# Sample states taken in pairs of sequences, the third tile's input loaded into its own place, and four weight loads held behind the first tile

### What is the reference?

```python
def step(s, qkv):                       # retention, layer 0; for a sample the one chunk is its 8 tokens
    qc, kc, vc = qkv
    scores = jnp.einsum('bihd,bjhd->bhij', qc, kc) * intra[None]
    o = jnp.einsum('bhij,bjhe->bihe', scores, vc)
    o = o + jnp.einsum('bihd,bhde->bihe', qc, s) * q_decay[None, :, :, None]
    s = s * chunk_decay[None, :, None, None] + jnp.einsum(
        'bjhd,bjhe->bhde', kc * k_decay[None, :, :, None], vc)
    return s, o

xp = xp + yp                            # yp: the mixer's output
xp = xp + swiglu(rms_norm(xp, norm_ffn[layer]), ffn_w1[layer], ffn_w3[layer], ffn_w2[layer])
```

### What does the change do?

Four parts. (1) The units of a state are put in another order: a pair is the same half of sequence j and of sequence j + 8, whose queries lie in different 32-row groups of the output; the two query matmuls of a pair are issued one behind the other when both casts are there, and then the first update, the second one a step later. (2) The input of tile 2 is loaded into `XE`, a place in the arena that `uT` uses later, once layer 0 of tile 1 is done, and the first norm of tile 2 reads it there; `xT[0]` is still loaded as before, for the residual. (3) The first weight unit for the mixers is loaded at once, and the next four wait until the whole input of tile 0 has landed. (4) The negated sinks and the ones beside the values move from the start to the first attention. The order of the norms and every string of `ORDER` change with it.

```diff
 ORDER = {
     "pe": (
...
     "pool": (
...
 }
-NORMS = [("m0", 0), ("m0", S), ("m0", 1), ("f0", 0), 0, ("m1", 0), ("f0", 1), 1, ("m1", 1), ("f1", 0), 2, ("fin", 0), ("m0", 2),
-         ("f1", 1), 3, ("fin", 1), ("m0", 3), ("f0", 2), 4, ("m1", 2), ("f0", 3), ("f0", S), 5, ("m1", 3), ("m1", S),
+NORMS = [("m0", 0), ("m0", S), ("m0", 1), ("f0", 0), 0, ("f0", 1), ("m1", 0), 1, ("m1", 1), ("f1", 0), 2, ("m0", 2), ("f1", 1), ("fin", 0),
+         3, ("fin", 1), ("m0", 3), ("f0", 2), 4, ("m1", 2), ("f0", 3), ("f0", S), 5, ("m1", 3), ("m1", S),
...
+        XE = arL[:, UT_AT:UT_AT + 2 * KC * TT].bitcast(F32).rearrange("p (k t) -> p k t", k=KC)
...
+        def state_unit(n):
+            j, a, w = n % (NB * 2) // 4, n // 2 % 2, n % 2
+            return n // (NB * 2), j + 8 * w, a
...
+        def x_of(it):
+            return XE if it == ("m0", 2) else xof(it[1], it[0] != "m0" or it[1] != S)
+
         def x_ready(it, kc):
             n_, t = it
+            if it == ("m0", 2):
+                return xed[kc], 2
...
             for n in range(NU):
-                h, b, a = n // (NB * 2), n // 2 % NB, n % 2
-                g, r = b // 4, b % 4
-                rows = slice(32 * g, 32 * g + 32)
+                h, b, a = state_unit(n)
...
-                q.wait_ge(cas, n)
-                e.matmul(o[rows, :], G1["Qz"][:, a, r, rows], G1["S0h"][:, n % 2, :], start=False, stop=r == 3 and a == 1)
+                if n % 2 == 0:
+                    q.wait_ge(cas, n + 1)
+                    for m in (n, n + 1):
+                        _, b, a = state_unit(m)
+                        r, rows = b % 4, slice(b // 4 * 32, b // 4 * 32 + 32)
+                        e.matmul(o[rows, :], G1["Qz"][:, a, r, rows], G1["S0h"][:, m % 2, :], start=False, stop=r == 3 and a == 1)
+                    h, b, a = state_unit(n)
+                r, rows = b % 4, slice(b // 4 * 32, b // 4 * 32 + 32)
                 bk = bank_of(q, GR, ("pk", n), g_free)
                 e.matmul(bk[:, :], G1["KZ"][rows, r, a * 128:(a + 1) * 128], gq[rows, 512:1024], start=True, stop=True).then_inc(*g_full(("pk", n)))
                 yield
...
                 for dm in range(8):
                     q.wait_ge(p_full, ("wo", t, dm))
+                    if t == 2:
+                        q.wait_ge(x0d[0][dm], 2)
...
         def dve_core(q):
             e = q.e
-            q.wait_ge(spd, 0)
-            e.tensor_scalar(out=nsk[:, :], in0=sp[:, SP_SINK:SP_SINK + 20], scalar1=-1.0, scalar2=None, op0=ALU.mult, op1=ALU.bypass).then_inc(*nsd(0))
-            for i in range(5):
-                e.memset(v1[:, i, :, 64:66], 1.0).then_inc(*vod(i))
-            yield
...
             def attention(t):
                 s_ = t == 3
+                if t == 0:
+                    q.wait_ge(spd, 0)
...
+                elif which == "L" and k > 0:
+                    q.wait_ge(x0d[0][KC - 1], 0)
                 elif which == "F":
                     q.wait_ge(pev, ("g", 0, 0, 0))
...
+            q.wait_ge(xw, (1, 7))
+            for kc in range(KC):
+                e.dma_start(out=XE[:, kc, :], in_=xin_p[kc][:, 2 * TT:3 * TT]).then_inc(*xed[kc](2))
+                yield
             for kc in range(KC):
                 x_load(2, kc)
                 yield
```

More of the change, by code:

```diff
@@ L28 @@
 WSLOT = 2048
+UT_AT = 13312
 NEG = -1e30
@@ L37 @@
     "pe": (
[22 rows of a table removed]
[22 rows of a table added]
     ),
     "act": (
[14 rows of a table removed]
[14 rows of a table added]
     ),
     "dve": (
[22 rows of a table removed]
[22 rows of a table added]
     ),
     "pool": (
-        "X2 L9 F5 L20 G3 L3 G3 F2 G1 F5 G1 F1 G1 F27 L2 G1 L3 G2 L2 G2 L1 G2 L1 G34 F1 G2 F3 G2 F1 G6 F2 G2 F2 G2 F2 G2 F2 G1 F5 G1 F2 G2 F3 G2 F1 G2 F3 G2 F2 "
-        "G2 F3 G2 F2 G2 F3 G2 F2 G2 F1 G171 X2 "
+        "X2 L9 F5 L20 G3 L3 G4 F1 G1 F1 G2 F2 G1 F1 G1 F2 G2 F3 G1 F1 G1 F2 G2 F3 G2 F3 G2 F2 G2 F3 G2 F2 G1 F1 G1 F2 G2 F3 G2 F2 G2 F1 G4 L2 G2 L3 G4 L1 G2 "
+        "L1 G2 L1 G2 L1 G28 F1 G1 F1 G1 F3 G6 F2 G2 F2 G2 F3 G2 F2 G2 F3 G2 F2 G2 F3 G2 F2 G2 F3 G2 F2 G2 F3 G2 F2 G2 F3 G2 F3 G145 X2 "
     ),
     "sp": (
[4 rows of a table removed]
[4 rows of a table added]
     ),
@@ L435, in build_program @@
                           ("s1", [2, NS], F32)])
+        assert A0["uT"].offset == UT_AT
         def kvg(t, h):
@@ L691, in build_program @@
         ysd = [sig(f"st_y{kc}", list(T4), 16) for kc in range(8)]
+        xed = [sig(f"ld_xe{kc}", [2], 16) for kc in range(8)]
         rpd, rps = sig("ld_rope", list(T4), 16), sig("ld_ropes", [0], 16)
@@ L1433, in act_ffn @@
                     n_ = NS if it[1] == S else TT
-                    x = xof(it[1], it[0] != "m0" or it[1] != S)
+                    x = x_of(it)
                     for kc in range(KC):
@@ L1672, in attention @@
                 s_ = t == 3
+                if t == 0:
+                    q.wait_ge(spd, 0)
+                    e.tensor_scalar(out=nsk[:, :], in0=sp[:, SP_SINK:SP_SINK + 20], scalar1=-1.0, scalar2=None, op0=ALU.mult, op1=ALU.bypass).then_inc(*nsd(0))
+                    for i in range(5):
+                        e.memset(v1[:, i, :, 64:66], 1.0).then_inc(*vod(i))
+                    yield
                 if s_:
@@ L1807, in dve_ffn @@
                     late = it[0] != "m0"
-                    x = xof(it[1], late)
+                    x = x_of(it)
                     dst = x if it[0] == "fin" else hof(it[1], late)
```

### What does the profiler show before the change?

One profiled execution on the slowest core, in us unless ns is written; L12 is line 12 of the kernel. 1 busy time (PEld: TensorE's weight loads), 2 busy tenths in 40 slices (PEclk: granted clock), 3 DMA queues, 4 the chain that ended last, 5 costly groups with the idle time before them and its releaser, 6 DMA issues.

```text
span 2180.5 us, 38474 instructions; the slowest of 8 cores (2167.8 to 2180.5 us)
## 1 busy us (share of the span) xinstructions
PE 1969.0 (90%) x11836; PEld 972.7 (45%) x12058; DVE 1159.2 (53%) x2947; ACT 770.3 (35%) x1480; POOL 206.3 (9%) x385
## 2 busy tenths in 40 slices
PE   1778799999999998949999899999999989997996
PEld 1334344444444444324444344444555545454554
DVE  2565446654466566437664656664466544666223
ACT  1234324342345355133443433444145324552111
POOL 0100010010111111111111110111000000000000
PEclk9899899999999999969999999999999989998998
DMA  7887797989755799985466675666442332332332
GB/s 171 169 203 183 165 225 202 209 192 233 216 187 166 214 202 221 226 264 193 162 218 200 214 228 161 217 214 198 160 129 95 106 107 83 119 107 95 106 120 95
DMA packets 127492, 380.27 MB, mean 174 GB/s; under 512 B 19744, under 2 KB 21792, under 8 KB 127264
## 3 DMA queue, kind: packets, MB, share of 16 engines
q1 hardware_dynamic: 84976, 253.00, 35.3%
q0 software_dynamic: 42320, 124.80, 27.2%
HBM read 332.78 MB, written 104.60 MB: 201 GB/s over the span
## 4 chain that ended last, share of the span: by engine, by line
PE 77%; DMA 9%; DVE 7%; issue 5%; ACT 1%; SPq 1%; POOL 0%; DVEq 0%; ACTq 0%; POOLq 0%
PE pb L831 36%; PE pb L1196 12%; PE pb L882 9%; PE pb L893 5%; DMA srs<-arG 5%; DVE hT L1842 2%; PE pb L1222 1%; PE pb L1224 1%; DMA sp<-spar 1%; DMA arG<-st_in 1%; PE pb L1036 1%; PE pb L936 1%; PE pb L924 1%; PE pb L1161 1%; PE pb L1021 1%
## 5 line engine op out<-in xcount | busy, mean ns | idle before, releaser
L831 PE MATMUL pb<-hT,wf 128*128 128x512 bf16 x2729 | 635.3, 380 | 10.8 <-DVE arF L1861 2.6
L831 PEld LDWEIGHTS pb<-hT,wf 128*128 128x128 bf16 x2816 | 266.1, 98 | 311.9 <-issue 23.4
L1196 PE MATMUL pb<-arF,wf 128*128 128x512 bf16 x1363 | 317.1, 379 | 9.9 <-DMA wf<-wt 6.4
L882 PE MATMUL pb<-wl,hT 128*128 128x512 bf16 x1003 | 239.7, 385 | 3.7 <-DVE arL L1552 1.0
L831 PE MATMUL pb<-hT,wl 128*128 128x512 bf16 x777 | 195.4, 399 | 8.6 <-DVE xT L1782 3.0
L1196 PEld LDWEIGHTS pb<-arF,wf 128*128 128x128 bf16 x1408 | 132.4, 98 | 157.6 <-issue 13.4
L1440 ACT ACTIVATE sq<-xT 128x512 bf16<-128x512 f32 x160 | 94.6, 624 | 237.9 <-PE pb L1153 125.4
L1873 DVE TENSOR_TENSOR xT<-pb,xT 128x512 f32<-128x512 f32 x128 | 88.4, 691 | 161.2 <-PE pb L1196 152.7
L882 PEld LDWEIGHTS pb<-wl,hT 128*128 128x128 bf16 x1024 | 97.4, 99 | 116.6 <-issue 15.5
L1365 ACT ACTIVATE arL<-pb,arL 128x256 bf16<-128x256 f32 (+1 forms) x256 | 98.5, 470 | 131.6 <-DVE arL L1700 129.0
L1868 DVE TENSOR_TENSOR arF<-arF,pb 128x512 bf16<-128x512 f32 x88 | 60.3, 685 | 123.7 <-PE pb L831 119.0
(11 more groups left out here) (194 smaller groups left out, 2393.9 us busy)
## 6 DMA issues: line engine op xcount, KB each, us to landing
wl<-wbd SPq DMA_DIRECT2D x123, 512.0 KB, 5.2
wf<-wbd SPq DMA_DIRECT2D x120, 512.0 KB, 4.2
wf<-wbd SPq DMA_DIRECT2D x96, 352.0 KB, 3.5
arG<-st_in POOLq DMA_DIRECT2D x128, 256.0 KB, 4.3
srs<-arG POOLq DMA_DIRECT2D x128, 256.0 KB, 4.2
wl<-wt POOLq DMA_DIRECT2D x41, 512.0 KB, 8.9
wbd<-wl SPq DMA_DIRECT2D x41, 512.0 KB, 9.7
wf<-wt POOLq DMA_DIRECT2D x40, 512.0 KB, 10.8
```

The source lines that it names most:

```text
L831: ins = e.matmul(bk[:, :n], unit[:, kc, cols], h[:, kc, :n], start=kc == 0, stop=kc == KC - 1)
L882: ins = e.matmul(bk[:, :], src[:, kc, c0:c0 + 128], unit[:, kc % 4, :], start=kc == 0, stop=kc == KC - 1)
L1196: ins = e.matmul(bk[:, :], unit[:, f, :], AFF["aT"][:, f, :], start=f == 0, stop=f == FH - 1)
```

### How long did it take before?

| what | value |
|---|---|
| time, median of 3 runs | 2185.57 us (2181.06 to 2492.2) |
| time of the profiled execution | 2181.5 us |
| its span on the slowest core | 2180.5 us (cores 2167.8 to 2180.5 us) |
| mean granted TensorE clock of that core | 0.962 |
| TensorE matmul busy | 1969.0 us, 90% |
| VectorE / ScalarE / GpSimd busy | 1159.2 / 770.3 / 206.3 us |
| chain that ended last | TensorE 77%, DMA 9%, VectorE 7%, issue 5% |
| of the chain: stores of states / loads of states | 5% / 1% |
| 0 to 55 us | TensorE busy 10.75 us, DMA share 0.72, 169 GB/s |
| 55 to 110 us | TensorE busy 42.27 us, DMA share 0.88, clock 0.85 |
| 330 to 495 us | TensorE busy 54.7 of each 55 us, clock 1.00 |
| 935 to 990 us | TensorE busy 28.70 us, DMA share 0.77, clock 0.63 |

### What was predicted before the run?

TensorE was taken to set the pace from about 275 us, waiting for data before that and at 935 to 990 us. 13 + 6 + 10 - 5 = 24 us off 2185 gave about 2161 us, between 2132 and 2192.

### Did it help?

Run time went down by 1.4%.

| | before | after |
|---|---|---|
| ratio of the times, 95% interval | 1 | 0.9861 (0.9842 to 0.9879) |
| runs behind the ratio | 2181.06, 2181.88, 2185.57 us | 2151.65, 2152.89 us |
| profiled span on the slowest core | 2180.5 us | 2151.9 us |
| TensorE matmul busy 0 to 275 us | 182.4 us | 202.4 us |
| first state query | 282.0 us | 258.8 us |

The kernel became faster by 1.4%, that is 2183.7 x 0.0139 = 30 us. The raw medians (2183.7 and 2191.0 us) don't show it, because two of the four runs after the change and one of the four before fell into a state in which the four cores of one die ran at a lower clock; the ratio leaves those out.

A forecast was written before the change was run, and what follows sets the result against it.

The forecast's parts named there:

- the largest term: The state queries issued in pairs: 64 second queries should become cheaper, counted as 13 us.
- the start: First 60 us, where TensorE waits 23.1 us for squares: holding back four weight units lands the input sooner, 6 us gained.
- the pairs less their wait: State queries: 13 us gained by 64 cheaper second queries, less 5 us charged for needing two states at once.
- the third tile's 10 us: Gap at 935 to 990 us: early input and earlier norm remove waits for squares and give TensorE projections, 10 us gained.
- the same bytes must still come before the projections can run: Start: reason for counting 6 us, not 15, with the DMA share already 0.72 to 0.88 there.
- the bounds of 6 and 20: State queries: the saving over 64 pairs runs from 64 x 0.1 = 6 us to 64 x 0.32 = 20 us.
- The pair's wait: State units: a pair needs two states at once with three buffers, and loads already wait for stores; 5 us charged.
- the strongest way to a slower kernel: Stretch bound by state traffic: some 5 us more wait in each of ten pairs loses 50 us, giving about 2206 us.

### Why was the prediction right, and where its terms were off?

The forecast was a gain of 24 us, within 2%; measured were 30 us (ratio 0.9861, interval 0.9842 to 0.9879). The direction and the size held, but the largest term was put in the wrong place. The term that fell short was the start, 6 us where 14 were measured; the pairs less their wait (13 - 5 = 8 us) brought 5 to 11, and the third tile's 10 us brought 7 to 11.

**The main cause is the start.** With four of the first five weight units held until the first tile's input has landed, and nothing else changed, the kernel before went from 2184.2 to 2170.1 us (ratio 0.9933, interval 0.9912 to 0.9955). With the hold taken out of the changed kernel on the same chip, the ratio to before rose from 0.9856 to 0.9918, which is 14 us. The two agree, so about 14 of the 30 us come from it. The prediction had 6 us for it. The step that failed was "the same bytes must still come before the projections can run", with the DMA share of 0.72 to 0.88 as its reason. The first projection needs the input, the parameters behind it and one weight unit, and not the other four. The load of the parameters (chain of work: start us, us, what) and the first projection (timeline of TensorE), in the kernel before and in the changed kernel:

```profile
9.46 29.59 DMA sp<-spar
...
46.35 0.59 PE L831 MATMUL pb<-hT,wl 128*128 128x512 bf16 x1
```

```profile
7.89 16.76 DMA sp<-spar
...
31.89 5.49 PE L847 MATMUL pb<-hT,wl 128*128 128x512 bf16 x16
```

The parameters, near the end of the line and needed by the first norm, land 16.8 us after their issue and not 29.6, that is at 24.7 us and not at 39.1. The first projection follows 7.2 to 7.3 us after them in both kernels, at 31.9 us and not at 46.4. The weight units that were held back, issued at 20.4 us, cost TensorE one wait of 3.1 us in the first 275 us. The busy share of the DMA engines was read as a bound, though the question was which bytes the first matmul waits for; nor was 0.72 in the first 55 us a ceiling, since it is 0.85 there in the changed kernel. Whether the parameters at the head of their queue, ahead of the input, would have done as much was not run. The page DMA: Bandwidth & Descriptors of the Trainium skill, section Queues, rings and completion order, says that each DMA engine takes turns between the queues that have work, packet by packet. The landing times agree, 16.8 against 29.6 us: the input and the parameters come through one queue and the weights through another, and with four weight units fewer in flight the first queue's loads come in sooner.

**The queries run side by side, as forecast.** The forecast left it open whether the second query of a pair costs 0.22 us or nearly nothing; it costs nearly nothing. The update starts 0.32 us after the first of the two, as it did behind a single query; with both queries in the same 32 columns, and still adjacent, it starts 0.54 us after. So the different columns are the cause and not the adjacency (different columns also mean different rows of the output, which no run tells apart). The page TensorEngine Tiling (Array Packing) of the Trainium skill, section Key Properties, says that different tiles of the array can load weights and multiply in parallel; the trace agrees, 0.32 against 0.54 us. The forecast counted 13 us between the bounds of 6 and 20; putting both into the same columns cost 9 us on the same chip (ratio 0.9898 against 0.9856). Taking the pairs apart, each query issued right before its own update, put 20 us of work back on TensorE (1988.3 us busy against 1968.5), but the kernel took only 5 us longer by the ratios (0.9883 against 0.9861), 11 by the medians.

**The pair's wait came, and the rest of the change hid it.** The forecast charged 5 us because a pair needs two states at once, and the strongest way to a slower kernel, 50 us lost, rested on that. All TensorE waits of queries for a cast in the whole run were 19.6 us in ten waits before, and 9.0 us in nine after, which looks like a gain. But with the pairs taken apart in the changed kernel they are 0.9 us, so that the pairing itself costs about 8 us of waiting, and it is the other parts that took the old waits away. From 935 to 990 us, in the gap, TensorE runs six state queries in place of eight.

**The third tile was right in the gap and blind to what the new order gave back elsewhere.** The forecast took 10 us for closing the gap near 950 us. From 900 to 1020 us TensorE was busy 88.2 us before and 102.3 after, and the clock rose from 0.83 to 0.91 (window, its length, busy times of TensorE, its weight loads, VectorE, ScalarE and GpSimd, the clock, the DMA share, GB/s; before, then after):

```profile
900.00:1020.00 120.00, 88.20 (x441) 39.55 (x448) 55.53 (x112) 35.04 (x59) 24.26 (x45) 0.83 0.77 215
```

```profile
900.00:1020.00 120.00, 102.28 (x532) 46.07 (x531) 67.02 (x152) 36.59 (x62) 16.73 (x31) 0.91 0.83 222
```

Within the new order the early load is worth much more than that. With the input loaded late and the norm moved behind the first tile's last norm, the kernel is no faster than before (ratio 1.0024), and with the input loaded early but the norm still there it is at 0.9939. So the load is worth 19 us and the norm's place, with the steps that go with it, 18 us. But these 37 us, the start's 14 and the queries' 9 are twice the 30 us that were gained. The parts therefore do not add up from the kernel before: the late input stalls the new order more than it stalled the old one (69.5 us busy from 900 to 1020 us, where the old order had 88.2), and the new order loses time elsewhere. TensorE's busy time shows it, 275 to 600 us and 600 to 1000 us, in the old order with the hold alone and then in the changed kernel (columns as above; both traces have all matmuls):

```profile
275.00:600.00 325.00, 319.66 (x1693) 150.44 (x1692) 172.03 (x435) 110.39 (x199) 34.84 (x66) 0.99 0.85 210
600.00:1000.00 400.00, 354.31 (x2146) 164.17 (x2145) 213.89 (x473) 158.57 (x313) 68.17 (x127) 0.94 0.78 207
```

```profile
275.00:600.00 325.00, 302.43 (x1498) 136.84 (x1499) 162.62 (x403) 103.44 (x173) 48.17 (x90) 0.97 0.91 222
600.00:1000.00 400.00, 371.62 (x2360) 174.81 (x2358) 229.28 (x529) 170.62 (x347) 61.96 (x115) 0.97 0.81 206
```

The 17 us of idle time that the changed kernel saves in the later stretch it has lost in the earlier one. The place is the end of the second tile's retention, from 440 to 570 us, in the kernel before, in the old order with the hold alone, and in the changed kernel:

```profile
440.00:570.00 130.00, 126.51 (x661) 59.93 (x672) 63.90 (x160) 41.58 (x69) 14.90 (x28) 0.99 0.90 216
```

```profile
440.00:570.00 130.00, 127.59 (x660) 59.09 (x658) 60.01 (x138) 36.50 (x60) 15.18 (x29) 0.99 0.88 211
```

```profile
440.00:570.00 130.00, 111.04 (x572) 51.15 (x571) 63.50 (x166) 38.58 (x65) 17.77 (x33) 0.93 0.85 210
```

TensorE does 15 us less there in the new order, and its clock falls to 0.93. Its waits from 480 to 560 us name the chain of two norms that come there and of the retention (changed kernel); before, its waits for norms there were 2.3 us:

```profile
PE pb L1177 <- DVE nst L1856: 6.5, 2, 3.9
PE pb L1169 <- ACT sq L1460: 3.9, 7, 1.6
PE pb L959 <- DVE arL L1659: 2.3, 2, 1.7
```

The change swaps these two norms: before, the first tile's norm ahead of its attention came first, and the second tile's norm ahead of its SwiGLU block after it. The timelines show what that takes away. Before, 5.3 us of the mixer's output projection stand between the squares of the first norm and its last step, and 4.6 us of attention projections between the two norms' last steps; in the changed kernel the second tile's norm needs that output projection and comes behind it, nothing stands in either place, and TensorE waits 2.6 and 3.9 us for the two last steps. That is how the timelines read; no run swapped the two norms back.

What is left of the third tile's part, against the kernel before and net of what the new order gives back, is 30 - 14 - 9 = 7 us. A second way to it is the changed kernel with the pairs taken apart (ratio 0.9883), which has the hold, the early input and the new order: against the hold alone (0.9933) it is 0.0050 x 2184 = 11 us faster, across two chips and with some 8 us either way. How that divides between the load, the norms and the new order was not settled, since the old order leaves the early norm no place: the queries' pairs and the early input were not run in the old order.

### What carries over to other kernels?

At the start of a kernel, list the bytes that the first matmul needs, and hold back every load that is not among them; a busy DMA engine says nothing about whether it moves the right bytes, and 12 to 15 us of a sooner start came to the end whole or nearly so, in the old order of work as in the new. Matmuls that use only 32 of the 128 columns are worth pairing across different columns and issuing one behind the other: the second is nearly free, but a pair waits until both of its operands are there, which took back 8 us of 20 here. A change that comes with a new order of work has to be taken apart in both orders: what a part is worth inside the new one (here 37 us for the third tile) can be several times what it brought (7 to 11 us).

### What did the runs show of the hardware?

From the start of a 512-column matmul to the start of the next pass 0.22 us where both have the same form and 0.31 to 0.32 us where the form changes (128x128, 128x32, 32x128), at a granted clock of 1.00 (2.4 GHz). A second one of the same form behind it costs 0.22 us (0.54 for both) in the same 32 columns, and less than the timeline resolves in other columns (0.32 for both). The page TensorEngine Tiling (Array Packing) of the Trainium skill, section Key Properties, says that a change of the tiling mode drains the engine; the trace fits that, with about 0.1 us for each change of form. Loads on one queue came in sooner when another queue held fewer: with four weight units held back, 166.5 KB of parameters landed 16.8 us after their issue and not 29.6.
